# Another order in the last two convolution units, and other buffers for late weight chunks

**Profiler page.** How to read it: one execution, slowest core, us unless ns; L and a number is a source line. 1 busy time by engine, 2 the same in 40 slices (tenths; PEclk the granted TensorE clock), 3 DMA queues, 4 the chain that set the end, 5 groups by cost and what they waited for, 6 DMA issues and landing times.

```text
span 461.6 us, 7491 instructions; the slowest of 8 cores (454.2 to 461.6 us)
## 1 busy us (share of the span) xinstructions
PE 450.0 (97%) x3016; PEld 338.8 (73%) x3016; DVE 247.6 (54%) x477; ACT 175.7 (38%) x314; POOL 10.5 (2%) x25
## 2 busy tenths in 40 slices
PE   8999999999999999999999999999999999999985
PEld 8877777888877877777787778777877755566642
DVE  0678773653477769568667665476566531110000
ACT  4744631554545436444444434343335120000001
POOL 0320000000000000000000000000000000000000
PEclk9999999999999999999999999999999999999996
DMA  7999836543865145144335499996885799999991
GB/s 209 283 329 340 284 102 225 197 168 140 250 203 183 47 138 182 48 165 154 108 126 177 122 297 332 339 320 206 256 272 157 263 312 342 333 327 305 352 339 30
DMA packets 30273, 103.41 MB, mean 224 GB/s; under 512 B 3408, under 2 KB 5232, under 8 KB 30240
## 3 DMA queue, kind: packets, MB, share of 16 engines
q1 hardware_dynamic: 28352, 101.45, 67.5%
q0 software_dynamic: 384, 0.78, 0.9%
q10 hardware_dynamic: 1504, 0.72, 0.6%
HBM read 102.67 MB, written 0.26 MB: 223 GB/s over the span
## 4 chain that ended last, share of the span: by engine, by line
PE 89%; DMA 7%; DVE 2%; SPq 1%; ACT 1%; issue 1%; DVEq 0%
PE bank L1467 23%; PE bank L1414 22%; PE bank L1417 11%; DMA raw<-in_weights 7%; PE bank L1491 7%; PE bank L1496 3%; PE bank L1624 2%; PE bank L1695 2%; PE bank L1644 2%; PE bank L1507 2%; PE bank L1667 2%; PE bank L1683 2%; PE bank L1631 2%; PE bank L1429 1%; PE bank L1425 1%; PE bank L1402 1%
## 5 line engine op out<-in xcount | busy, mean ns | idle before, releaser
L1414 PE MATMUL bank<-h_both,whi 128*128 128x512 f32 x432 | 106.1, 398 | 0.0
L1414 PEld LDWEIGHTS bank<-h_both,whi 128*128 128x128 f32 x432 | 79.1, 188 | 20.1 <-issue 3.2
L1136 DVE SCALAR_TENSOR_TENSOR grp<-bank,vec,grp 128x511 f32<-128x511 f32 (+2 forms) x72 | 53.9, 748 | 49.3 <-ACT grp L729 47.6
L900 DVE TENSOR_TENSOR raw_low<-raw,whi 128x1024 fp32r<-128x1024 f32 x53 | 64.4, 1219 | 27.6 <-ACT whi L600 27.5
L600 ACT ACTIVATE whi<-raw 128x1024 fp32r<-128x1024 f32 x53 | 55.7, 1054 | 29.7 <-PE bank L1496 26.9
L1417 PE MATMUL bank<-h_both,raw_low 128*128 128x512 f32 x216 | 53.6, 390 | 0.0
L1417 PEld LDWEIGHTS bank<-h_both,raw_low 128*128 128x128 f32 x216 | 40.6, 188 | 8.6
L729 ACT ACTIVATE grp<-bank,vec 128x512 f32<-128x512 f32 x24 | 18.7, 778 | 62.3 <-issue 39.7
L1467 PE MATMUL bank<-raw,h_own 128*64 128x256 f32 x320 | 39.8, 387 | 0.0
L1467 PE MATMUL bank<-raw,uf 128*64 128x256 f32 x256 | 31.5, 405 | 2.1 <-DMA raw<-in_weights 2.1
L1491 PE MATMUL bank<-whi,h_both 128*128 128x512 f32 x128 | 31.8, 401 | 0.0
(11 more groups left out here) (269 smaller groups left out, 537.7 us busy)
## 6 DMA issues: line engine op xcount, KB each, us to landing
raw<-in_weights SPq DMA_DIRECT2D x188, 512.0 KB, 10.5
x_all<-in_x SPq DMA_DIRECT2D x4, 512.0 KB, 7.9
raw<-in_weights SPq DMA_DIRECT2D x2, 256.0 KB, 18.5
cst<-in_consts POOLq DMA_DIRECT2D x1, 278.0 KB, 8.1
mask<-in_consts POOLq DMA_DIRECT2D x1, 256.0 KB, 9.2
g_final<-in_g_final ACTq DMA_DIRECT2D x2, 128.0 KB, 10.9
x_own<-in_x ACTq DMA_DIRECT2D x2, 128.0 KB, 9.2
w<-in_w POOLq DMA_DIRECT2D x1, 192.0 KB, 10.5
```

The costliest lines, as they stand in the source:

```text
L900: V.tensor_tensor(w_lo[:], arrival(UNITS[n])[0][:], w_hi[:].bitcast(F32), ALU.subtract).then_inc(wlo_ready, 1)
L1136: ins = V.scalar_tensor_tensor(grp[:, j, back:S], acc(p)[:, 0:S - back], vec[:, tap:tap + 1], grp[:, j, back:S], ALU.mult, ALU.add)
L1414: T.matmul(acc(p)[:], w_hi[:, k * P:(k + 1) * P], part[:, k, :], start=(k == 0 and n == 0), stop=False)
```

**Timings so far.**

| what | before |
|---|---|
| median of three runs | 462.23 us |
| the profiled execution's own time | 463.68 us |
| its span (slowest core, core 1) | 461.6 us |
| spans of cores 0, 2, 4, 6 | 454.2, 454.9, 454.3, 455.7 us |
| spans of cores 1, 3, 5, 7 | 461.6, 458.3, 458.6, 458.4 us |
| granted TensorE clock, core 1; cores 3, 5, 7 | 0.991; 0.999, 1.000, 0.998 |
| TensorE busy (PE) | 450.0 us, 97% |
| DMA moved | 103.41 MB, mean 224 GB/s |
| load of one chunk, issue to landing (median) | 10.5 us |
| load queue's wait for C's upper products (L1442) | 6.1 us, once |
| TensorE's waits for chunks in the last 37 us | 2.1 us, twice, longest 1.9 us |

**Task.**

```python
h = rms_norm(x, g_norm_mix)
proj = h @ w_in
z, xbc, dt_raw, q, kv, att_g, mix_g = jnp.split(proj, SPLIT_POINTS, axis=-1)
xbc = jax.nn.silu(causal_dwconv(xbc, conv_w, conv_b))
xs, bm, cm = jnp.split(xbc, [D_INNER, D_INNER + SSM_GROUPS * SSM_STATE], axis=-1)
y = ssd_chunked(xs, dt, a, bm, cm) + d_skip * xs          # 8 groups
y_ssm = rms_norm(y * silu(z)) @ w_ssm_branch
y_att = attention(q, kv, att_g) @ w_attn_branch
x = x + (g_ssm * y_ssm + g_att * y_att) @ w_o
h = rms_norm(x, g_norm_mlp)
x = x + jnp.square(jax.nn.relu(h @ w_up)) @ w_down
```

**Patch.** In `last_units` the upper products of C come first, then those of B, now all of `h_lo` ahead of all of `h_hi`; the lower products follow as before. C's upper products now wait until C's lower part has been made. The semaphore `hlo_spent` counts three stages instead of one, and the late buffers are waited for one stage each: C's `whi` buffer (1), four buffers in `h_lo` (2), B's `whi` buffer (3). The four buffers in `h_hi` come after the last product, as before.

```diff
-RING, MORE, MID, HALF, FREED = 17, 4, 10, 4, 6
+RING, MORE, MID, HALF, FREED = 17, 4, 10, 6, 4
...
-        more_at += [h_at + 4 * D * n for n in range(4, 8)]
-        more_at += [split_at + 4 * D * n for n in (0, 1)] + [h_at + 4 * D * n for n in range(4)]
+        more_at += [split_at + 4 * D] + [h_at + 4 * D * n for n in range(4, 8)] + [split_at]
+        more_at += [h_at + 4 * D * n for n in range(4)]
...
                     elif place >= RING + MORE + MID:
-                        sp.wait_ge(hlo_spent, 1)
+                        sp.wait_ge(hlo_spent, 1 if place == RING + MORE + MID else 2 if place < RING + MORE + MID + HALF - 1 else 3)
...
             def last_units(ib, pb, ic, pc):
 
-                free(pb)
-                number_b, b_hi, b_lo = parts(ib)
-                for k in range(KT):
-                    for n, part in enumerate((h_hi, h_lo)):
-                        T.matmul(acc(pb)[:], b_hi[:, k * P:(k + 1) * P], part[:, k, :], start=(k == 0 and n == 0), stop=False)
                 free(pc)
                 number_c, c_hi, c_lo = parts(ic)
+                pe.wait_ge(wlo_ready, number_c + 1)
                 for k in range(KT):
                     mm = T.matmul(acc(pc)[:, 0:2 * EXT].rearrange("p (a t) -> p a t", a=2), c_hi[:, k * P:(k + 1) * P], h_ext[:, :, k, :],
                                   start=(k == 0), stop=False)
                 mm.then_inc(hlo_spent, 1)
+                free(pb)
+                number_b, b_hi, b_lo = parts(ib)
+                for part in (h_lo, h_hi):
+                    for k in range(KT):
+                        mm = T.matmul(acc(pb)[:], b_hi[:, k * P:(k + 1) * P], part[:, k, :], start=(k == 0 and part is h_lo), stop=False)
+                    mm.then_inc(hlo_spent, 1)
                 pe.wait_ge(wlo_ready, number_b + 1)
```

**Effect.** The edit saved 0.53% of the run time.

The changed kernel takes 459.81 us (median of 12 runs) against 462.69 us for the kernel before, run as often on the same chip. The ratio is 0.9947, with a 95% interval of 0.9932 to 0.9962: about half a per cent faster. (The medians are of all twelve runs; the ratio leaves out a few slow ones, such as two after, of 514 and 526 us, in which all four cores of one die ran at a lower clock.)

What follows compares the result with a forecast made beforehand. The prediction took core 1's weight stream to bound the kernel, with TensorE's work pacing the end afterwards: 462.2 - 2.1 = 460.1 us, perhaps about 458 if the clock held. Likeliest 459.8 us, range 457.4 to 461.9.

Steps and rivals of the forecast that it cites:

- The stream ends the slowest core, and TensorE waits for its last chunks: Core 1's end: the weight stream, DMA share near 1 from about 362 to 450 us; TensorE waits 1.88 and 0.20 us.
- The hole of 2.2 us at 358 to 362 us closes, with the new loads arriving as the earlier ones run out: Just after the last units began: buffers freed at about 355.7 and 357.6 us bring data at about 360, closing 2.2 us.
- The rest of the stream moves up by 2.2 us: Weight stream after the hole: all later loads should come 2.2 us earlier.
- The new wait of C's upper products for C's lower part costs nothing: Start of the last units: C's lower part is made by 353.78 us, a microsecond before the unit starts, so no cost.
- What can be won is TensorE's wait, 2.1 us, since its own work then paces the end: Core 1's last chunks: TensorE's two waits, 2.1 us in all, are just about the possible gain.
- If the shorter wait keeps the clock, the time comes to about 458 us: After core 1's 1.88 us wait: clock at 0.50, eight instructions take 1.97 instead of 1.08 us; keeping it gives about 458.
- The likeliest case: Whole kernel: the single most likely time forecast, 459.8 us, in a range of 457.4 to 461.9.
- the sum of 460.1: Whole kernel: 462.2 us before, less TensorE's waits of 2.1 us, gives 460.1 us.
- Two releases, of one buffer and then of four, as one mechanism: Last units: C's upper products free one buffer at about 355.7 us, half of B's four more at 357.6; together closing the hole.
- The rival on bandwidth: Weight streams of all cores: filling their holes at once, they merely share the same bandwidth; little won, no separate chance given.

**Why the prediction was right, and where one of its steps was not.**

The main cause: the weight stream of the slowest core stood idle for about 2.2 us (the "hole") while it waited for buffers, and that core then waited for the stream at its end. The change lets the first of these buffers go 1.05 us after the last units begin, where it was 4.69 us; the idle time is gone, and with it most of the wait at the end (on core 1 all of its 2.1 us, while on core 5 0.79 us are left). The kernel falls from 462.69 to 459.81 us, 2.9 us by the medians and 2.5 us by the ratio (interval 1.8 to 3.1 us). With the new order of the products but the old release of the buffers the kernel took 0.9996 of the time before, no gain at all.

- *The stream ends the slowest core, and TensorE waits for its last chunks.* Right. With about 2.9 us of late loads cut out of the kernel before (an estimate, from two chunks of 512 KB at 340 GB/s), all products kept, it took 0.9954 of its time, as much as the change wins (0.9953 on another chip), though the hole was still there.
- *The hole of 2.2 us at 358 to 362 us closes, with the new loads arriving as the earlier ones run out.* Right: on core 1 the DMA share of 360 to 362 us went from 0.06 to 1.03, on core 3 from 0.06 to 1.04. It is not the stream's only idle stretch, though the prediction names no other: just ahead of the last units core 1's DMA share was 0.01, 0.00 and 0.26 in the three stretches of 346 to 352 us, a longer hole, and the change leaves it (0.21, 0.00 and 0.00). No run closes that one; by the cut of loads in the changed kernel, told below, there is nothing left for it to win here.
- *The rest of the stream moves up by 2.2 us.* Right in kind, its size not shown. The DMA engines' busy time from 448 to 452 us, when only the last chunks were left, fell from 2.2, 2.2, 2.7 and 1.6 us on cores 1, 3, 5 and 7 to 1.8, 0.5, 0.6 and 0.1 us, that is by 0.4 to 2.0 us; core 1, with the 0.4, had come to its last units 1.1 us later.
- *The new wait of C's upper products for C's lower part costs nothing.* Right: it was made by 353.99 us and first needed at 354.94 on core 5, and the new order with this wait alone changed nothing.
- *What can be won is TensorE's wait, 2.1 us, since its own work then paces the end.* Right in kind and nearly in size: the gain was 2.5 us by the ratio, and 0.47% or 2.2 us on another chip. Cutting some 2.9 us of loads from the changed kernel moved its ratio from 0.9953 to 0.9952 only. And core 0, which never waited for a last chunk, won nothing by its own closed hole (DMA share of 356 to 358 us 0.34 before and 1.07 after; span 454.2 and 454.6 us). A part of the close agreement is luck: the 2.1 us were read in one execution, slower than the median from which they were taken, and the median itself was 462.23 us by three runs and 462.69 by twelve.
- *If the shorter wait keeps the clock, the time comes to about 458 us.* This step failed. The condition came true: in the ten runs of the changed kernel behind the ratio no core has a mean clock under 0.996. The time was 459.81 us all the same. Core 1's clock fell to 0.50, the lower of its two levels (1.2 GHz of 2.4), after its 1.88 us wait in the trace before, and from there the last 24 matmul instructions took 5.65 us (1.97 and 3.68) against 3.03 (1.08 and 1.95) with the clock at 1.00. So that one execution had 2.6 us of clock to win beside its 2.1 us of wait, and the profiled executions do lie 4.4 us apart (463.68 and 459.31 us). But to come to about 458 the prediction took the clock's loss off the median, where the fall of the clock is rare: of 36 runs of the kernel before on the two chips of the experiments, three show a core with a mean clock under 0.995, and these took 461.85 to 462.70 us against medians near 461. The clocks of the twelve runs behind the 462.69 us are not on record, so a small part of the gain there may be the clock; how much stays open. The likeliest case lay 0.3 us below the sum of 460.1, presumably for its sake, so that it came so near to the measured 459.81 us is luck.
- *Two releases, of one buffer and then of four, as one mechanism.* Their shares were not told apart in the prediction. With the four buffers in `h_lo` alone released early the kernel took 0.9965 (0.9954 to 0.9977), about three quarters of the gain; that the two `whi` buffers bring the remaining 0.12% is likely and not shown, as the intervals overlap.

The rival on bandwidth, that all cores fill their holes at once and merely share what there is, did not come true. In 400 to 440 us, at a DMA share of 1.00, the eight cores together moved 2625 GB/s before and 2599 after, 1% less. And no core paid for another's gain: on another chip the core of each pair (0 and 1, 2 and 3, and so on) that ended first had a mean span of 455.4 us before and 454.7 after, the other one 458.2 and 456.4 (15 and 7 runs).

**What to carry to other kernels.**

Where a stream of loads runs at its limit to the end, look back for the last stretch in which it stood idle, and ask what released it: the order of the work ahead of it can be chosen so that the readers of a large buffer finish first, at no cost in work. Before counting on the whole hole, measure how long the compute engine waits for the stream at the end; here that was all that could be won, on the cores that waited. And read a profiled execution against the spread of the other runs: what one core did in it, here a fall of the clock, need not be in the median, so it is not to be taken off the median.

**What the runs showed of the hardware.**

A free buffer is not a moving stream. On core 1 of the kernel before the load queue issued at 359.54 us, at once when it was let go, and the first of the new bytes moved after 362.0, about 2.4 us later; the loads ahead of them had run out at about 361.0 (DMA share 0.10 in 360.8 to 361.0 us, 0.00 from there to 362.0). The queue's issues (start, duration) and three short stretches (share and GB/s last):

```profile
359.54 3.63 SPq L544 DMA_DIRECT2D raw<-in_weights  x6
```

```profile
361.50:361.75 0.25, 0.25 (x5) 0.25 (x4) 0.00 (x0) 0.25 (x1) 0.00 (x0) 1.00 0.00 0
361.75:362.00 0.25, 0.25 (x5) 0.25 (x4) 0.00 (x0) 0.25 (x1) 0.00 (x0) 1.00 0.00 0
362.00:362.25 0.25, 0.25 (x4) 0.21 (x5) 0.00 (x0) 0.25 (x1) 0.00 (x0) 1.00 0.65 115
```

The delay is not one figure. In the longer hole ahead of the last units, with nothing left in flight on either core, core 0 issued at 347.43 us and its first bytes moved in 348.25 to 348.50, about 1 us later; core 1 issued at 349.47 and its first bytes moved in 351.25 to 351.50, about 2 us later, while core 0 was already loading. Whether the neighbour's loads cause the difference is not shown. For core 1 a release thus has to come some 2 to 2.5 us ahead of the time at which the earlier loads run out; the one at 359.5 came about 1.5 us ahead.

The cores go in pairs. In the profiled execution before, cores 0, 2, 4 and 6 ended at 454.2 to 455.7 us and their neighbours 1, 3, 5 and 7 at 458.3 to 461.6. It is not always the same one: with the new order alone, cores 0 and 1 ended at 457.8 and 455.7, cores 4 and 5 at 456.1 and 459.5, cores 6 and 7 at 458.5 and 454.4. While both stream they move the same (328 and 329 GB/s on cores 0 and 1 in 400 to 440 us, before; all eight cores moved 326 to 329). In 448 to 450 us, when cores 0, 2 and 4 had no more to load (0, 3 and 0 GB/s), cores 1, 3 and 5 moved 382, 363 and 395 GB/s. The Trainium skill, HBM Reference, Specifications (TRN2), says that the two cores of a domain share its bandwidth; the rise when the neighbour stops agrees with it. Which core of a pair gets ahead, and why, no run here shows.
